# The recurrence of a hybrid RWKV-7 encoder step: woven projection passes in 12 stretches a turn instead of 21

## The chip, the core and the metric

The kernel runs on one core of a Trainium2 chip. The metric is the device time of one execution in microseconds (us). A core has five engines that run beside each other, each with its own queue: TensorE (PE) multiplies matrices, VectorE (DVE), ScalarE (ACT) and GpSimd (POOL) work elementwise, SyncE (SP) issues transfers. They wait for each other on semaphores. The median of three runs is 3962.51 us (3958.93 to 3973.31).

## The reference

One layer, two request groups (a prompt of 2048 rows, a sample of 32) and shared weights, all in float32:

```python
h = modulate(x, P["norm_mix_g"][l], sh1, sc1)
proj = h @ P["w_in"][l]                       # (2080, 1024) @ (1024, 5376)
p_r, q, k, v, gates = jnp.split(proj, [R_PROJ, R_PROJ + D_A, R_PROJ + 2 * D_A, R_PROJ + 3 * D_A], axis=-1)
y_r, s_new, last_row = rwkv7_branch(p_r, ...)
y_a = attend(q, k, v, ...)
merged = gate_r * (y_r @ P["w_br_r"][l]) + gate_a * (y_a @ P["w_br_a"][l])
x = x + g1 * (merged @ P["w_out"][l])
x = x + g2 * (jnp.square(jax.nn.relu(h2 @ P["w_ff1"][l])) @ P["w_ff2"][l])
```

The RWKV branch is a recurrence over the tokens with a 64x64 state for each of 8 heads:

```python
sa = jnp.einsum("bhvk,bhk->bhv", S, kk_t)
S = S * w_t[:, :, None, :] - sa[..., None] * (kk_t * a_t)[:, :, None, :] + v_t[..., None] * k_t[:, :, None, :]
o_t = jnp.einsum("bhvk,bhk->bhv", S, r_t)
```

## The kernel before

The stages follow each other: modulation, first norm, the 14 tiles of the projection that feed the recurrence, the recurrence, attention, merge, MLP. A projection tile is 128 output columns of `proj` for all 2080 rows. It is done in five blocks of 416 rows; a block is 24 passes, each one matmul of 128x416 (line 544), over 8 slices of the inner dimension and three products (high x high, high x low, low x high parts). So a tile is 120 passes. Each finished block is copied out of its bank by ACT (`evacuate`, line 556) and stored; two banks alternate.

The recurrence takes the prompt in 16 turns of 128 tokens (two chunks of 64) and the sample in a 17th turn of one chunk. Within a turn the tokens are solved in closed form: small matmuls of 64x64 on quarters of PE's array, with DVE, ACT and POOL copying, masking and scaling between them. PE's groups of a turn stand in a fixed order, `PE_STEPS`: ss, wa, g, kn, bon, gb, gl, gk, N2, L2, V, KtT, L4, X2, X3, BtT, y, yt, LV, Y2T, Y2, Y4T, Q2, Q3; then RH, R2, SA, rS, O, S for each of the two chunks; then OT. The ones that matter here:

- OT turns the normed output of a turn. It needs DVE's result "on". On DVE it is followed by the four operations yg, yb, yv, yr, and, in the next turn, by "ssm" (line 881), a clamp of the norms that the group ss has made.
- wa and g make decay, rate and gate inputs. kn spreads the powers of the norms; it needs POOL's step "kn" (line 1108, tile mask_lt), which needs ssm.
- L4, X2, X3, y and so on are products of the triangular solve; each result is copied out of its bank by DVE or ACT before the next group reads it. BtT turns a tile and needs no answer.
- RH needs the state. Then R2 needs DVE's sum of RH; SA needs ACT's copy of R2; rS needs nothing new; O and S need ACT's copy of SA; DVE then makes the new state from S.

The other 28 tiles of the projection are woven into this stage: 28 x 120 = 3360 passes, 198 or 199 in a turn and 180 in the last. The table `FILL_AT` holds weights: after a step that stands in it, PE's queue gets that step's share of the turn's passes (`passes` and `after` of the class `Fill`, and `fill` in `tensor_turn`). One such run of passes is called a stretch here. The same table decides at which places ACT evacuates blocks (`take`), and ACT, POOL and SP make and load the weights of the tiles to come (`his`, `los`, `loads`): a place gets the blocks that PE has done by then. Every engine's queue is written in program order; there is no scheduler.

Of the kernel before, what the change touches and what calls it, by code (L numbers as in the profile page):

```python
# [655 lines left out]
def per_chunk(*steps):  # L656
# [11 lines left out]
PE_STEPS = ["ss", "wa", "g", "kn", "bon", "gb", "gl", "gk", "N2", "L2", "V", "KtT", "L4", "X2", "X3", "BtT", "y", "yt",  # L668
            "LV", "Y2T", "Y2", "Y4T", "Q2", "Q3"] + per_chunk("RH", "R2", "SA", "rS", "O", "S") + ["OT"]

FILL_AT = {"g": 26, "kn": 36, "bon": 40, "gk": 9, "KtT": 8, "L4": 3, "X2": 8, "BtT": 5, "LV": 3, "Y2": 8, "Y4T": 5, "Q2": 8,
           ("RH", 0): 5, ("R2", 0): 5, ("rS", 0): 3, ("S", 0): 10, ("RH", 1): 5, ("R2", 1): 5, ("rS", 1): 3, ("S", 1): 50, "OT": 4}
BLOCK = 3 * KD
TILE = NB * BLOCK
FILL_TILES = IN_T - RT
# [9 lines left out]
class Fill:  # L685
# [3 lines left out]
    def __init__(self):  # L689
        total = FILL_TILES * TILE  # L690
        self.start = [c * (total - SAMPLE_FILL) // NCH for c in range(NCH + 1)] + [total]
        self.weight = sum(FILL_AT.values())
        self.his, self.los, self.loads = {(0, "W"): [1]}, {(0, LO_EARLY): [1]}, {(0, LO_EARLY): [1, 2]}
# [15 lines left out]
    def passes(self, c, step):  # L709

        done = sum(FILL_AT.get(s, 0) for s in PE_STEPS[:PE_STEPS.index(step)])
        return self.start[c] + done * (self.start[c + 1] - self.start[c]) // self.weight
# [1794 lines left out]
```

How the kernel before makes its waits and increments, by code:

```python
    def wait(self, eng, step, turn):  # L86
        eng.wait_ge(self.sem, (turn - self.base) * self.per + self.place[step])
# [1 line left out]
    def skip(self, eng, step, turn):  # L89
        at = self.place[step]
        assert at == self.last % self.per + 1, (step, at, self.last)
        self.last += 1
        eng.wait_ge(self.sem, (turn - self.base) * self.per + at - 1)
        eng.sem_inc(self.sem, 1)
# [55 lines left out]
                def step(ins):  # L150
                    n[0] += 1
                    ins.then_inc(made, 1)
                    pool.wait_ge(made, n[0])
# [45 lines left out]
            @block.tensor  # L200
            def _(pe):
                pe.wait_ge(made, k.made_total)
                pe.wait_ge(loaded, 16 * (len(VECS) + len(CROWS) + 3))
                pe.transpose(ps[:, 0:NVEC], rows[:, :], k.ident[0:NVEC, 0:NVEC])
                pe.transpose(ps[:, 128:128 + NCROW], crows[:, :], k.ident[0:NCROW, 0:NCROW]).then_inc(turned, 1)
# [1 line left out]
            @block.vector  # L207
            def _(dve):
                dve.wait_ge(turned, 1)
                dve.tensor_copy(k.vec[:, :], ps[:, 0:NVEC]).then_inc(kept, 1)
                dve.tensor_copy(k.cvec[:, :], ps[:, 128:128 + NCROW]).then_inc(kept, 1)
                dve.wait_ge(kept, 2)
                r = VROW["k_a"]
                dve.tensor_scalar(k.one_minus_ka[:, :], k.vec[:, r:r + 4], -1.0, 1.0, ALU.mult, ALU.add).then_inc(kept, 1)
# [27 lines left out]
    def make_rows(self, pe, s, par, nth):  # L242
        pe.wait_ge(self.loaded[par], 16 * nth)
        self.mod_s.wait(pe, "mod", s)
        for kk in range(KD):
```

## Time and profile before

| what | us |
|---|---|
| median of three runs (lowest, highest) | 3962.51 (3958.93, 3973.31) |
| profiled execution | 3969.37 |
| its span, first to last instruction | 3967.7 |
| PE busy in the span | 3692.9 |
| DVE, ACT, POOL busy in the span | 1811.6, 1159.6, 414.8 |

The span is one execution as the hardware profiler took it; the profiled execution's own time also has what lies around the span. The page groups instructions by line and operands. A timeline row is a run of equal instructions in order of time: start, duration from the first start to the last end, engine, line, operation, output<-inputs, shape, count, and in brackets the idle time ahead of it with what ended it. A small float32 matmul leaves two records, a projection pass one. Ends of matmuls are modelled, and a pass is shown for longer than the distance to the next; so PE's costs are read from start to start. The recurrence takes most of the time from 543 to 1680 us.

### The profile page before, as it was taken

The numbers are of one execution on the slowest core, as the hardware profiler recorded it, in microseconds if no ns is written. First come the engines' busy times: TensorE is split into PE (matmuls) and PEld (weight loads), VectorE is DVE, ScalarE is ACT, GpSimd is POOL, SyncE is SP. The second block draws the span as 40 slices with busy tenths as digits, with TensorE's granted clock in tenths as the row PEclk, the third lists the DMA queues.
The fourth block names the chain that finished last, engine by engine and source line by source line (L and its number), as shares of the span: only waits on it lengthen the run. The fifth ranks groups of instructions, "written<-read, shape, count | busy, mean of one in ns | idle before, by whom it ended". The sixth has DMA issues, their size and how long they took to land. (4 is left out here: it accounts for less than half of the span.)

```text
span 3967.7 us, 77440 instructions
## 1 busy us (share of the span) xinstructions
PE 3692.9 (93%) x32984; PEld 3111.6 (78%) x32984; DVE 1811.6 (46%) x3145; ACT 1159.6 (29%) x1959; POOL 414.8 (10%) x316
## 2 busy tenths in 40 slices
PE   6789989999999999959969995999999999999997
PEld 2389978888888888746669995777778888888886
DVE  2733334444444445458853333434454444455443
ACT  1411112222222222226631222323332333333322
POOL 1310112122212121100000000001100110000001
PEclk9999999999999999969979997999999999999999
DMA  6712221211111211250043332233334334333332
GB/s 199 233 66 68 70 68 53 65 55 61 57 60 57 63 56 55 49 195 17 17 157 117 111 104 85 81 106 85 91 103 125 93 96 138 95 96 96 112 98 67
DMA packets 491795, 359.19 MB, mean 91 GB/s; under 512 B 25024, under 2 KB 477272, under 8 KB 490464
## 3 DMA queue, kind: packets, MB, share of 16 engines
q1 hardware_dynamic: 443456, 295.24, 25.0%
q10 hardware_dynamic: 48032, 59.46, 4.5%
q8 instruction: 241, 3.95, 0.4%
q14 instruction: 66, 0.54, 0.0%
HBM read 273.30 MB, written 81.34 MB: 89 GB/s over the span
## 5 line engine op out<-in xcount | busy, mean ns | idle before, releaser
L544 PE MATMUL proj_ps<-h_hi,w_hi 128*128 128x416 f32 x1680 | 603.9, 359 | 14.9 <-POOL w_lo L529 14.8
L544 PE MATMUL proj_ps<-h_lo,w_hi 128*128 128x416 f32 x1680 | 602.6, 359 | 0.0
L544 PE MATMUL proj_ps<-h_hi,w_lo 128*128 128x416 f32 x1680 | 602.2, 358 | 0.0
L1744 PE MATMUL ff_ps<-h_hi,ff_hi 128*128 128x512 f32 x1024 | 407.2, 398 | 21.0 <-DVE ff_lo L2248 21.0
L1744 PE MATMUL ff_ps<-hidden_hi,ff_hi 128*128 128x512 f32 x1024 | 403.7, 394 | 1.8 <-DVE ff_lo L2248 1.8
L1744 PE MATMUL ff_ps<-h_lo,ff_hi 128*128 128x512 f32 x1024 | 400.6, 391 | 0.0
L1744 PE MATMUL ff_ps<-h_hi,ff_lo 128*128 128x512 f32 x1024 | 400.5, 391 | 0.0
L1744 PE MATMUL ff_ps<-hidden_lo,ff_hi 128*128 128x512 f32 x1024 | 399.3, 390 | 0.0
L1744 PE MATMUL ff_ps<-hidden_hi,ff_lo 128*128 128x512 f32 x1024 | 398.8, 389 | 0.0
L2135 ACT ACTIVATE ff_hi<-ff_raw 128x1024 fp32r<-128x1024 f32 x256 | 270.5, 1057 | 395.3 <-PE ff_ps L1744 389.2
L2248 DVE TENSOR_TENSOR ff_lo<-ff_raw,ff_hi 128x1024 fp32r<-128x1024 f32 x256 | 316.4, 1236 | 122.9 <-ACT ff_hi L2135 122.7
L544 PEld LDWEIGHTS proj_ps<-h_hi,w_hi 128*128 128x128 f32 x1680 | 315.8, 188 | 30.6 <-issue 20.4
L544 PEld LDWEIGHTS proj_ps<-h_lo,w_hi 128*128 128x128 f32 x1680 | 316.4, 188 | 18.0 <-issue 8.0
L544 PEld LDWEIGHTS proj_ps<-h_hi,w_lo 128*128 128x128 f32 x1680 | 315.9, 188 | 15.8 <-issue 6.1
L2309 DVE TENSOR_TENSOR hidden<-hidden 128x512 f32<-128x512 f32 x128 | 88.5, 692 | 365.3 <-ACT hidden L2193 365.3
L1744 PEld LDWEIGHTS ff_ps<-h_hi,ff_hi 128*128 128x128 f32 x1024 | 193.2, 189 | 70.2 <-DVE ff_lo L2248 23.4
L2319 DVE SCALAR_TENSOR_TENSOR x_blocks<-ff_ps,modulation,x_blocks 128x512 f32<-128x512 f32 x128 | 96.1, 751 | 327.2 <-PE ff_ps L1744 327.2
L1744 PEld LDWEIGHTS ff_ps<-hidden_hi,ff_hi 128*128 128x128 f32 x1024 | 192.1, 188 | 49.7 <-issue 6.1
L1744 PEld LDWEIGHTS ff_ps<-h_hi,ff_lo 128*128 128x128 f32 x1024 | 193.2, 189 | 41.1
L1744 PEld LDWEIGHTS ff_ps<-h_lo,ff_hi 128*128 128x128 f32 x1024 | 193.2, 189 | 40.5 <-issue 1.4
L1744 PEld LDWEIGHTS ff_ps<-hidden_hi,ff_lo 128*128 128x128 f32 x1024 | 192.2, 188 | 41.0
L1744 PEld LDWEIGHTS ff_ps<-hidden_lo,ff_hi 128*128 128x128 f32 x1024 | 192.3, 188 | 38.1
(306 smaller groups left out, 5582.1 us busy)
## 6 DMA issues: line engine op xcount, KB each, us to landing
ff_raw<-in_w_ff SPq DMA_DIRECT2D x256, 512.0 KB, 4.1
keep_proj<-proj_out ACTq DMA_DIRECT2D x140, 208.0 KB, 1.9
ada_w<-in_w_ada SPq DMA_DIRECT2D x24, 1024.0 KB, 5.8
w_raw<-in_w_in SPq DMA_DIRECT2D x42, 512.0 KB, 3.9
gates<-keep_proj SPq DMA_DIRECT2D x80, 208.0 KB, 2.5
keep_proj<-proj_out SPq DMA_DIRECT2D x70, 208.0 KB, 1.9
rows_mixed<-keep_proj SPq DMA_DIRECT2D x16, 896.0 KB, 5.8
x_then_x<-keep_xT SPq DMA_DIRECT2D x40, 208.0 KB, 2.5
```

What stands on the lines that cost most here:

```text
L544: mm = pe.matmul(self.ps[u][:, 0:BW], w[:, par, kk, :], a[:, kk, cols], start=(kk == 0 and j == 0), stop=(kk == KD - 1 and j == 2))
L1744: mm = pe.matmul(out, w(i), x(kt), start=(first and i == 0 and j == 0), stop=(last and i == n - 1 and j == 2))
L2135: w.hi_s.done(act.activation(w.whi[:, s % 2], w.raw[:, s % 4], ACT.Copy), s)
L2248: w.lo_s.done(dve.tensor_tensor(w.wlo[:, s % 2], w.raw[:, s % 4], w.whi[:, s % 2].bitcast(F32), ALU.subtract), s)
L2309: w.sq_s.done(dve.tensor_tensor(w.r[:, f % 2, :], w.r[:, f % 2, :], w.r[:, f % 2, :], ALU.mult), f)
L2319: w.x_s.done(dve.scalar_tensor_tensor(out=x_of(t)[:, m, :], in0=w.ps[u % 2][:, :], scalar=k.mod[:, 40 + m, 0:1], in1=x_of(t)[:, m, :], op0 ...
```

## The change

The table of weights is replaced by one with 12 entries for 21:

```diff
-FILL_AT = {"g": 26, "kn": 36, "bon": 40, "gk": 9, "KtT": 8, "L4": 3, "X2": 8, "BtT": 5, "LV": 3, "Y2": 8, "Y4T": 5, "Q2": 8,
-           ("RH", 0): 5, ("R2", 0): 5, ("rS", 0): 3, ("S", 0): 10, ("RH", 1): 5, ("R2", 1): 5, ("rS", 1): 3, ("S", 1): 50, "OT": 4}
+FILL_AT = {"kn": 54, "bon": 60, "gk": 10, "KtT": 9, "X2": 9, "LV": 4, "Y2": 10, "Q2": 9,
+           ("RH", 0): 6, ("S", 0): 11, ("RH", 1): 6, ("S", 1): 62}
```

The sum of the weights is 249 before and 250 now, so a weight is worth about 0.8 passes in both. The number of passes in a turn and the order of the small groups stay. In turn 2, for one, g 20, kn 29, bon 32, L4 2, X2 6, BtT 4, Y2 6, Y4T 4, both R2 4, both rS 2, both RH 4, S of chunk 1 40 and OT 4 become kn 42, bon 48, X2 8, Y2 8, both RH 5 and S of chunk 1 50, and nothing after g, L4, BtT, Y4T, R2, rS and OT.

On PE, from OT of the first turn (kk_scale) to kn of the second (mask_lt) there stands before, with ss, wa and g in the middle, where the brackets name the semaphores that a row waits for:

```order
L1171 MATMUL wkv_two<-two_identities,kk_scale 64x64 [waits wkv_act,wkv_dve]
L1171 MATMUL wkv_two<-two_identities,kk_scale 64x64 x15
L544 MATMUL proj_ps<-h_hi,w_lo 128x416
L544 MATMUL proj_ps<-h_hi,w_hi 128x416
L544 MATMUL proj_ps<-h_lo,w_hi 128x416
L544 MATMUL proj_ps<-h_hi,w_lo 128x416
L1195 MATMUL wkv_two<-mask_gt_outer,solve 128x2 [waits wkv_dve,front_pool]
L1195 MATMUL wkv_two<-mask_gt_outer,solve 128x2 x3
L1205 MATMUL wkv_two<-rows_mixed,w_a_up 128x128 [waits wkv_act,front_act,rows_loaded]
L1205 MATMUL wkv_two<-rows_mixed,w_a_up 128x128 x7
L1210 MATMUL wkv_two<-rows_mixed,g_up 128x128 [waits wkv_dve,front_dve]
L1210 MATMUL wkv_two<-rows_mixed,g_up 128x128 x3
```

and 20 passes behind it, ahead of kn. Now there stands in the same place:

```order
L1171 MATMUL wkv_two<-two_identities,kk_scale 64x64 [waits wkv_act,wkv_dve]
L1171 MATMUL wkv_two<-two_identities,kk_scale 64x64 x15
L1195 MATMUL wkv_two<-mask_gt_outer,solve 128x2 [waits wkv_dve,front_pool]
L1195 MATMUL wkv_two<-mask_gt_outer,solve 128x2 x3
L1205 MATMUL wkv_two<-rows_mixed,w_a_up 128x128 [waits wkv_act,front_act,rows_loaded]
L1205 MATMUL wkv_two<-rows_mixed,w_a_up 128x128 x7
L1210 MATMUL wkv_two<-rows_mixed,g_up 128x128 [waits wkv_dve,front_dve]
L1210 MATMUL wkv_two<-rows_mixed,g_up 128x128 x3
L1216 MATMUL wkv_two<-identity,mask_lt 64x128 [waits wkv_pool]
L1216 MATMUL wkv_two<-identity,mask_lt 64x128 x7
```

The four passes after OT and the 20 after g have gone to places behind kn.

On PE, from R2 of chunk 0 to O in the first turn (the first row is R2, the one that waits for DVE and ACT is SA, state,kap_rho is rS, solve,rho_bh is O) there stands before:

```order
L1188 MATMUL wkv_two<-solve 64x64 [waits wkv_dve]
L1188 MATMUL wkv_two<-solve 64x64 x7
L544 MATMUL proj_ps<-h_lo,w_hi 128x416
L544 MATMUL proj_ps<-h_hi,w_lo 128x416
L544 MATMUL proj_ps<-h_hi,w_hi 128x416
L544 MATMUL proj_ps<-h_lo,w_hi 128x416
L1188 MATMUL wkv_two<-solve 64x64 [waits wkv_dve,wkv_act]
L1188 MATMUL wkv_two<-solve 64x64 x7
L1188 MATMUL wkv_two<-state,kap_rho 64x64 x8
L544 MATMUL proj_ps<-h_hi,w_lo 128x416
L544 MATMUL proj_ps<-h_hi,w_hi 128x416
L1188 MATMUL wkv_two<-solve,rho_bh 64x64 [waits wkv_act]
```

and now:

```order
L1188 MATMUL wkv_two<-solve 64x64 [waits wkv_dve]
L1188 MATMUL wkv_two<-solve 64x64 x7
L1188 MATMUL wkv_two<-solve 64x64 [waits wkv_dve,wkv_act]
L1188 MATMUL wkv_two<-solve 64x64 x7
L1188 MATMUL wkv_two<-state,kap_rho 64x64 x8
L1188 MATMUL wkv_two<-solve,rho_bh 64x64 [waits wkv_act]
```

The four passes between R2 and SA and the two between rS and O are gone from there, in both chunks. DVE's queue is the same row for row; on ACT some evacuations stand earlier or later among the copies, and 8 of 27 makings of w_hi are at another place.

## Rows read from the trace of the kernel before

**Rows 1.** Page: busy us (share) and instructions; costliest group: busy, mean ns, idle

```profile
PE 3692.9 (93%) x32984; PEld 3111.6 (78%) x32984; DVE 1811.6 (46%) x3145; ACT 1159.6 (29%) x1959; POOL 414.8 (10%) x316
...
L544 PE MATMUL proj_ps<-h_hi,w_hi 128*128 128x416 f32 x1680 | 603.9, 359 | 14.9 <-POOL w_lo L529 14.8
```

**Rows 2.** Windows of the recurrence: length, busy of PE, PEld, DVE, ACT, POOL; PEclk, DMA

```profile
551.00:1677.00 1126.00, 1115.63 (x18983) 973.05 (x18982) 514.42 (x840) 284.98 (x534) 235.15 (x160) 1.00 0.20 57
```

**Rows 3.** Waits of PE in the same stretch: us in total, times, longest

```profile
PE wkv_two L1171 <- DVE kk_scale L869: 6.4, 15, 0.6
```

**Rows 4.** Timeline of PE: OT, g, kn; a run of passes; the next OT

```profile
881.45 1.15 PE L1171 MATMUL wkv_two<-two_identities,kk_scale 64*64 64x64 f32 x32 [0.55 <-DVE kk_scale L869]
...
885.36 1.16 PE L1210 MATMUL wkv_two<-rows_mixed,g_up 128*128 128x128 f32 x8
...
890.24 1.09 PE L1216 MATMUL wkv_two<-identity,mask_lt 128*64 128x128 f32 x16
...
940.74 0.35 PE L544 MATMUL proj_ps<-h_hi,w_hi 128*128 128x416 f32 x1
...
947.93 0.35 PE L544 MATMUL proj_ps<-h_hi,w_lo 128*128 128x416 f32 x1
948.65 1.15 PE L1171 MATMUL wkv_two<-two_identities,kk_scale 64*64 64x64 f32 x32 [0.37 <-DVE kk_scale L869]
```

**Rows 5.** Timeline of PE: L4; X2; X3; y and yt; LV

```profile
912.56 0.69 PE L1164 MATMUL wkv_two<-solve 64*64 64x64 f32 x32
...
913.76 0.69 PE L1164 MATMUL wkv_two<-solve 64*64 64x64 f32 x32
...
915.71 0.69 PE L1164 MATMUL wkv_two<-solve 64*64 64x64 f32 x32
...
917.76 1.16 PE L1164 MATMUL wkv_two<-solve 64*64 64x64 f32 x64
918.74 1.10 PE L1164 MATMUL wkv_two<-decay_and_a,kap_kh 64*64 64x64 f32 x32
```

**Rows 6.** Timeline of DVE: yg; the first mask after gb; the copy of X3

```profile
882.65 0.69 DVE L869 TENSOR_TENSOR kk_scale<-wkv_two,channel_vectors 128x512 f32<-128x512 f32 x1 [1.25 <-PE wkv_two L1171]
...
905.38 0.69 DVE L869 TENSOR_TENSOR solve<-wkv_two,mask_lt 128x512 f32<-128x512 f32 x1 [6.11 <-PE wkv_two L1177]
...
916.47 0.69 DVE L931 COPY solve<-wkv_two 128x512 f32<-128x512 f32 x1 [2.45 <-PE wkv_two L1164]
```

**Rows 7.** Timeline of POOL: the power that kn needs

```profile
885.69 1.63 POOL L1108 TENSOR_TENSOR mask_lt<-mask_lt,minus_half 128x8 f32<-128x8 f32 x1 [4.83 <-DVE mask_lt L881]
```

**Rows 8.** Timeline of PE: RH, R2 (chunk 0); RH, R2, SA, rS, O (chunk 1)

```profile
928.11 0.41 PE L1188 MATMUL wkv_two<-state,kap_rho 64*64 64x64 f32 x16
...
929.57 0.46 PE L1188 MATMUL wkv_two<-solve 64*64 64x64 f32 x16
...
935.25 0.46 PE L1188 MATMUL wkv_two<-state,kap_rho 64*64 64x64 f32 x16
...
936.60 0.46 PE L1188 MATMUL wkv_two<-solve 64*64 64x64 f32 x16
...
937.93 0.46 PE L1188 MATMUL wkv_two<-solve 64*64 64x64 f32 x16
938.22 0.63 PE L1188 MATMUL wkv_two<-state,kap_rho 64*64 64x64 f32 x16
...
939.36 0.34 PE L1188 MATMUL wkv_two<-solve,rho_bh 64*64 64x64 f32 x8
```

**Rows 9.** Timeline of ACT: the copy of R2; the copies of SA and rS

```profile
937.12 0.39 ACT L1024 ACTIVATE solve<-wkv_two 128x256 f32<-128x256 f32 x1 [4.46 <-PE wkv_two L1188]
938.46 0.82 ACT L1024 ACTIVATE solve<-wkv_two 128x256 f32<-128x256 f32 x2 [0.95 <-PE wkv_two L1188]
```

**Rows 10.** Timeline of PE in the merge stage: a wait for DVE

```profile
2146.71 0.45 PE L1744 MATMUL merge_pso<-merged_hi,merge_w_hi 128*128 128x416 f32 x1 [2.59 <-DVE merged_lo L1903]
```

**Rows 11.** Windows of the merge stage behind that wait, columns as in rows 2

```profile
2148.20:2151.50 3.30, 3.30 (x11) 3.15 (x10) 0.00 (x0) 0.00 (x0) 0.00 (x0) 0.50 0.02 6
```

## The prediction

> **What bounds the kernel now.** I read the busy line first: TensorE (PE) is busy for 3692.9 of 3967.7 us, and the projection pass (one matmul of 128x416, line 544) is its largest group [rows 1]. The change touches only the recurrence, so the second view is that stage alone: of 1126.0 us PE is busy 1115.6, at a granted clock of 1.00, which is its upper level, 2.4 GHz; DVE has 514, ACT 285, POOL 235 [rows 2]. The third is what PE waits for there: 6.4 us for DVE ahead of the step OT, in 15 waits, and for nothing else as long [rows 3]. So the order of before hides nearly every answer that the solve needs from ACT, DVE and POOL, and a turn (OT at 881.45 to OT at 948.65, 67.2 us [rows 4]) is PE's work laid end to end. There are 16 such turns and a shorter 17th for the sample. What PE saves in a turn is saved in the end, and what it has to wait is lost, as long as no other engine becomes late.
>
> **What a pass and a stretch cost.** In the run of passes behind S of chunk 1, 940.74 to 947.93 holds 38 steps: 0.189 us a pass [rows 4]. The number of passes in a turn stays (198 or 199), so they cost the same in both orders; I take them out and compare what is left at each place. A stretch between two small groups costs more than its passes: L4 to X2 takes 1.20 with two passes in it, 0.82 without them, while two groups of that kind that follow each other directly (y and yt, 917.76 to LV at 918.74) take 0.98, so 0.49 each [rows 5]. That is 0.33 us a stretch, and nine stretches a turn go: this is what the change can save.
>
> **The nine places, without their passes.** What decides at each is whether the next group's input is there.
>
> 1. After L4 and after Y4T. X2 needs older results of DVE and POOL, and Q2 one that DVE makes while Y4T runs; no new wait. -0.33 each, -0.66 a turn.
>
> 2. After OT and after g, both ahead of kn. Before, OT starts at 881.45 and kn at 890.24 [rows 4]: 8.79 with 24 passes (4.54) in it, so 4.25. kn needs POOL's power of the norms; that needs DVE's clamp, which stands in DVE's queue behind the four closing operations of the turn before (yg, yb, yv, yr), and yg needs OT. yg starts at 882.65, 1.20 after OT [rows 6]; POOL runs from 885.69 for 1.63, to 5.87 after OT [rows 7]. With no pass ahead of kn, PE is through with ss, wa and g about 4.1 after OT (g started 3.91 after it with four passes, 0.76, in between, and I take 1.0 of its 1.16 [rows 4]) and waits some 1.8 us. kn starts at 5.9: 5.9 - 4.25 = +1.65 a turn. All passes stand behind the waiting kn in PE's queue. The 42 and 48 passes that now follow kn and bon (29 and 32 before) hide nothing new: DVE already stood idle for 6.11 us until gb came [rows 6].
>
> 3. After BtT. X3 to y takes 2.05 with four passes [rows 5], 1.29 without. y needs DVE's copy of X3, 916.47 for 0.69 [rows 6], done 1.45 after X3 began; with 0.05 to be released (estimate) 1.50. +0.21.
>
> 4. After R2, in both chunks. R2 to SA is 936.60 to 937.93 with four passes [rows 8], 0.57 without. SA needs ACT's copy of R2, 937.12 for 0.39 [rows 9]; with the release it can start 0.96 after R2. +0.39, twice, +0.78. Where ACT has a block to evacuate at that moment it is a few tenths more; seven of 140 blocks now end in the passes ahead of an R2, and six did before. Two makings of w_hi stand ahead of an R2 copy with no passes left as cover, about 1 us each: +2 in all, an estimate.
>
> 5. After rS, in both chunks. SA to O is 937.93 to 939.36 with two passes [rows 8], 1.05 without. ACT's copy of SA starts 0.53 after SA and takes about 0.39 (two copies in 0.82 [rows 9]); O can start at 0.97. -0.08, twice, -0.16.
>
> **The stretches that grow.** S of chunk 1 gets 50 passes for 40. OT waited 0.37 there for DVE [rows 4]; that wait goes: -0.37. RH of chunk 0 gets 5 for 4: it took 1.46 to R2 where chunk 1 took 1.35 with as many passes [rows 8], so half of the fifth lies in a wait: -0.1. The others grow by one or two passes inside cover that is there already. The evacuations on ACT and the making of the next weights on ACT and POOL have a whole tile of 120 passes and stay ahead; if that cover went, PE would wait at the first pass of a tile, and no row has such a wait in this stage.
>
> **The sum.** A turn: -0.66 + 1.65 + 0.21 + 0.78 - 0.16 - 0.37 - 0.1 = +1.35 us; 16 turns, +21.6. The sample's turn has one chunk, and its kn is among the 16: -0.66 + 0.21 + 0.39 - 0.08, about -0.1. The first turn starts cold and now has kn ahead of its first pass: between 0 and +1.6, taken as +1. With the two w_hi the sum is about +24. The profiled execution took 3969.4 us, 6.9 above the median of the runs, 3962.5: so 3993 in its terms and 3986 in the median's. A measurement of this kernel tells 0.5%, 20 us, from no change, and the forecast lies just above that.
>
> What no row shows is PE in these waits themselves. At kn the ends are -0.2 a turn (no wait, a little saved) and +1.65; I take the upper one, for POOL's row is the nearest, and nothing that it hangs on is moved. At R2 they are -0.29 (0.28 for the group alone, SA at 937.93 to rS at 938.22 [rows 8]) and +0.39, and I take the upper one for ACT's row.
>
> **The rivals.**
>
> A. The clock falls in the new wait. In a later stage PE waited 2.59 us for DVE until 2146.71 [rows 10], and from 2148.2 to 2151.5 it ran at a granted clock of 0.50, 1.2 GHz [rows 11]. In the new order about 4 us of small groups and a wait of 1.8 follow each other in every turn. A drop of that length costs half of it, 1.7 us; in each of 16 turns that is +27 more: 4013. For it speaks that row. Against it: the wait is a third shorter, the small groups never lowered the clock in this stage [rows 2], and a turn that loses 1.7 us need not lose it again in the next. The Trainium skill, page TensorE: Matmul & The Clock Gate, section Why this matters for your kernels, warns of idle gaps between bursts of matmuls for this reason; the row agrees for 2.59 us, and none here shows 1.8.
>
> B. Nothing is bare: the answers of the other engines come inside the small groups, kn's above all. Then each place saves its stretch: kn -0.2, L4 and Y4T -0.66, BtT -0.3, R2 -0.6, rS -0.6, OT's wait -0.37, RH -0.1; -2.8 a turn, -45, so 3917, faster. It decides as soon as all new waits of a turn are under 2.8 us; I count 1.8 + 0.5 + 1.4 + 0.4 = 4.1. Against it stand the 5.87 of POOL, the 0.96 of ACT and the 1.50 of DVE, each from rows 6 to 9. The Trainium skill, page TensorEngine Tiling (Array Packing), section Key Properties, says that a change of tiling mode drains TensorE. By it g's stretch, full rows on both sides, saves hardly anything and OT's only half, which is the -0.2 here; by the row of L4 it would be -0.66, and B would end at 3910. My own sum is the same by both, as kn waits for POOL either way.
>
> C. Only kn waits as I say and the rest is covered: 1.65 - 0.66 - 0.3 - 0.6 - 0.6 - 0.37 - 0.1 = -1.0 a turn, 3947, no change that can be told. Against it: rows 6 and 9. Between C and my sum lie cases in which the round trips are some tenths shorter than counted.
>
> **Chances.** My sum 0.62; with its errors, a few tenths a turn or some 8 us, two thirds of that lies over +20 us. A, in many turns, 0.17. Between C and my sum 0.13, a third of it over +20. B or C in full 0.08, of which 0.05 is faster. Slower by over 0.5%: 0.41 + 0.17 + 0.04 = 0.62; within 0.5%: 0.21 + 0.09 + 0.03 = 0.33; faster: 0.05. The range goes from a quarter of my sum to nearly all of A: 3968 to 4010.
>
> **What would show it.** In the profile after, PE waits for POOL's mask_lt (the power) ahead of kn's matmuls (L1216) 16 times for 1.5 to 2 us; SA's groups (L1188) wait for ACT 33 times for 0.6 to 0.7 and O's for 0.2; y waits for DVE 17 times for 0.5; OT waits no more; DVE's idle time until gb grows; a turn is 68.5 us, a pass still 0.189. A granted clock under 1.00 in the stage would be A. A turn under 67 us, or a kn that starts within 5.5 us of OT, would prove me wrong.

## The result and the profile after

The changed kernel takes 3992.05 us (median of 4 runs, 3991.17 to 3995.57), the kernel before in the same comparison 3962.69 (4 runs, 3958.93 to 3973.31): a ratio of 1.0070, 95% interval 1.0055 to 1.0086, so 22 to 34 us slower. The forecast was 3986, slower. The two profiled executions, 3969.37 and 3991.17, differ by 21.8. In these two traces the stage itself, from the start of ss in the first turn to the start of OT in the last, takes 1133.8 us before (543.39 to 1677.21) and 1156.5 after (543.84 to 1700.39): +22.7.

The page's line of engines and the window of the recurrence answer to [rows 1, 2]; the columns are the same.

```profile
PE 3671.8 (92%) x32984; PEld 3122.2 (78%) x32984; DVE 1813.2 (45%) x3145; ACT 1163.3 (29%) x1959; POOL 415.0 (10%) x316
...
551.00:1700.00 1149.00, 1091.81 (x18973) 981.48 (x18972) 516.83 (x840) 286.81 (x534) 235.32 (x160) 1.00 0.19 56
```

PE does the same 32984 matmuls and is busy for 21 us less, in a span that is 22 us longer: 57 us stand idle in the stage, where it was 10. DVE, ACT and POOL do what they did. The granted clock is still 1.00, at the upper level, in this window and in each stretch of 10 us within it.

The waits of PE in that stretch, against the one row of [rows 3]:

```profile
PE wkv_two L1216 <- POOL mask_lt L1108: 25.7, 16, 1.6
PE wkv_two L1188 <- ACT solve L1024: 20.5, 33, 2.1
PE wkv_two L1164 <- DVE solve L931: 6.1, 17, 0.6
```

kn waits for POOL's power 16 times, SA for ACT's copy 33 times, y for DVE's copy 17 times; the wait ahead of OT is gone. That is 52 us of new waits; what no longer costs (the stretches and the wait ahead of OT) pays back somewhat over half of it.

PE's timeline of turn 5 shows the places: OT, g, kn; L4 with X2 as one row of 64; X3; y with yt; R2, SA, O; and the next OT. It answers to [rows 4, 5, 8].

```profile
818.48 1.15 PE L1171 MATMUL wkv_two<-two_identities,kk_scale 64*64 64x64 f32 x32
...
821.63 1.16 PE L1210 MATMUL wkv_two<-rows_mixed,g_up 128*128 128x128 f32 x8
824.40 1.09 PE L1216 MATMUL wkv_two<-identity,mask_lt 128*64 128x128 f32 x16 [1.61 <-POOL mask_lt L1108]
...
852.36 1.16 PE L1164 MATMUL wkv_two<-solve 64*64 64x64 f32 x64
...
854.99 0.69 PE L1164 MATMUL wkv_two<-solve 64*64 64x64 f32 x32
...
856.50 1.16 PE L1164 MATMUL wkv_two<-solve 64*64 64x64 f32 x64 [0.35 <-DVE solve L931]
...
867.61 0.46 PE L1188 MATMUL wkv_two<-solve 64*64 64x64 f32 x16
868.58 0.46 PE L1188 MATMUL wkv_two<-solve 64*64 64x64 f32 x16 [0.50 <-ACT solve L1024]
...
869.54 0.34 PE L1188 MATMUL wkv_two<-solve,rho_bh 64*64 64x64 f32 x8
...
886.54 1.15 PE L1171 MATMUL wkv_two<-two_identities,kk_scale 64*64 64x64 f32 x32
```

kn starts 5.92 after OT, and its row names POOL. POOL's own row, with DVE's clamp and the first mask after gb (to be held against [rows 6, 7]), says when that answer was there:

```profile
822.71 1.64 POOL L1108 TENSOR_TENSOR mask_lt<-mask_lt,minus_half 128x8 f32<-128x8 f32 x1 [6.29 <-DVE mask_lt L881]
...
822.48 0.15 DVE L881 TENSOR_SCALAR mask_lt<-wkv_two 128x8 f32<-128x8 f32 x1
...
845.00 0.69 DVE L869 TENSOR_TENSOR solve<-wkv_two,mask_lt 128x512 f32<-128x512 f32 x1 [9.62 <-PE wkv_two L1177]
```

POOL ends at 824.35, 5.87 after OT as in the kernel before, and kn starts 0.05 later. DVE made the clamp no later than before; PE only came sooner. DVE then stands idle for 9.62 us until gb.

The long wait among SA's 33 is in turn 13. The two rows of PE are R2 and SA; those of ACT are what stands in its queue between them.

```profile
1417.30 0.46 PE L1188 MATMUL wkv_two<-solve 64*64 64x64 f32 x16
1419.84 0.46 PE L1188 MATMUL wkv_two<-solve 64*64 64x64 f32 x16 [2.08 <-ACT solve L1024]
...
1417.47 0.52 ACT L556 ACTIVATE proj_out<-proj_ps 128x416 f32<-128x416 f32 x1 [2.56 <-PE proj_ps L544]
...
1418.46 1.06 ACT L525 ACTIVATE w_hi<-w_raw 128x1024 fp32r<-128x1024 f32 x1 [0.47 <-ACT proj_out L556]
1419.42 0.37 ACT L1024 ACTIVATE solve<-wkv_two 128x256 f32<-128x256 f32 x1
```

ACT takes up the evacuation of a block and the making of w_hi first, since they stand ahead of R2's copy in program order, and the copy that SA needs starts 2.1 us after R2.

### The profile page after: what moved, and what is told of

Read it like the earlier page. It is cut to its first block and busy times, and to the rows that moved or that the text cites. A ratio compares the mean times of both kernels' runs of the same rounds, so it can differ in the third digit from the quotient of the medians.

```text
span 3989.3 us, 77440 instructions
## 1 busy us (share of the span) xinstructions
PE 3671.8 (92%) x32984; PEld 3122.2 (78%) x32984; DVE 1813.2 (45%) x3145; ACT 1163.3 (29%) x1959; POOL 415.0 (10%) x316
```

## Experiments

Each kernel was timed against the kernel before on the same chip. The first four share its runs (median 3963.88), so do the next two (3966.87) and the last two (3965.16); kernels that don't share them are compared by their ratios. The traces allow a closer comparison, of the stage alone. Outside of it the kernels are the same, and yet the ten traces differ there: the stage starts between 539.9 and 543.8 us, and behind it follow 2281.6 to 2290.4 us. So the length of the stage is given with each experiment (1133.8 before, 1156.5 in the changed kernel); it comes from one execution each.

**The wait ahead of kn alone.** g and kn get their stretches back, the rest of the changed table stays:

```diff
-FILL_AT = {"kn": 54, "bon": 60, ...
+FILL_AT = {"g": 26, "kn": 28, "bon": 60, ...
```

> The changed table with g's stretch back: 20 of kn's 42 passes stand ahead of kn again, all else as in the changed kernel. My theory (the loss is uncovered answers, kn's the largest): PE's wait for POOL ahead of kn (25.7 us in 16 waits) goes to zero, OT to kn without passes falls from 5.92 to about 4.15, 1.75 less in 16 turns, so 28 us less than the changed kernel: about 3964, no change against before. Rival 1 (the loss is ACT's evacuations and weight making that fall ahead of the copies of R2, kn's wait is hidden later in the turn): at most 5 us less, 3987 to 3992.

Measured: 3959.71, ratio 0.9991 (0.9981 to 1.0001). Against the changed kernel's 1.0070 that is 31 us less, for 25.7 us of waits; the stage takes 1130.4 in the trace, 26.1 less. Its waits of PE:

```profile
PE wkv_two L1188 <- ACT solve L1024: 20.4, 33, 2.1
...
PE wkv_two L1164 <- DVE solve L931: 6.1, 17, 0.6
```

kn's line is gone and the others stand as they were. So this one wait is the whole loss of the change, within the uncertainty; the other places and the grown stretches come out about even (the stage is 3.4 us shorter than before). One thing was not expected. In turn 13 SA waits as in the changed kernel, and this time the clock fell; the window behind it has columns as in [rows 2].

```profile
1395.25 0.46 PE L1188 MATMUL wkv_two<-solve 64*64 64x64 f32 x16 [2.07 <-ACT solve L1024]
...
1395.80:1399.00 3.20, 3.20 (x81) 3.05 (x78) 0.70 (x2) 0.74 (x2) 0.00 (x0) 0.50 0.02 5
```

**The waits ahead of SA alone.** Both R2 get their stretches back:

```diff
-           ("RH", 0): 6, ("S", 0): 11, ("RH", 1): 6, ("S", 1): 62}
+           ("RH", 0): 6, ("R2", 0): 5, ("S", 0): 11, ("RH", 1): 6, ("R2", 1): 5, ("S", 1): 52}
```

> The changed table with the stretches after R2 back (4 passes each, taken from S of chunk 1, which keeps 42). My theory: R2 to SA without passes falls from 0.97 (1.16 and 1.04 on the mean with ACT's evacuations in the way) to 0.58 to 0.62, so 0.4 to 0.5 in 33 chunks, 13 to 17 us less than the changed kernel: 3975 to 3979, still slower than before. Rival 1 (most of the loss is at R2): 20 us less or more, 3972 or under. Rival 2 (each stretch costs more than it covers): no gain, 3992 or over.

Measured: 3978.84, ratio 1.0034 (1.0023 to 1.0045); by the ratios 14 us less than the changed kernel, with 16 us less of waits:

```profile
PE wkv_two L1216 <- POOL mask_lt L1108: 25.7, 16, 1.6
...
PE wkv_two L1188 <- ACT solve L1024: 4.3, 7, 1.4
```

R2 to SA is 0.59 without its passes in the median, as before. kn's wait did not move: the two losses are independent. The stage takes 1146.0 in the trace, only 10.6 less: blocks that ACT now evacuates behind its copy of R2 stand ahead of its copy of SA, and five of the seven waits that are left, 2.8 of the 4.3 us, are ahead of O.

**The two stretches that cover nothing.** The kernel before, without those after L4 and Y4T; their passes go to X2 and Q2:

```diff
-... "KtT": 8, "L4": 3, "X2": 8, ... "Y4T": 5, "Q2": 8,
+... "KtT": 8, "X2": 11, ... "Q2": 13,
```

> The kernel before with only the stretches after L4 and Y4T gone (their passes go to X2 and Q2): the two places where the next group's input was ready. My theory: 0.3 us saved at each, 0.6 a turn, 17 turns, 10 us less than before: about 3952, and no new wait of PE at X2 or Q2. Rival 2 (a stretch costs nothing but its passes, the passes beside it only move): 3962, no difference at L4 to X2 and Y4T to Q2 once the passes are taken out.

Measured: 3951.25, ratio 0.9969 (0.9958 to 0.9981): 12.3 us faster than the kernel before, 0.36 for each of 34 stretches (0.33 was forecast). By the rows a stretch costs 0.31: both places go from 0.82 without their passes to 0.51, 10.4 us in all. The stage takes 1119.4, 14.5 less; of the other 4 us some 2 lie in the first turn, outside of the two places. Its rows of PE: L4 with X2, Y4T with Q2, each now one group of 64 as y and yt are; and the one wait, that of before:

```profile
838.37 1.16 PE L1164 MATMUL wkv_two<-solve 64*64 64x64 f32 x64
...
849.52 1.16 PE L1164 MATMUL wkv_two<-solve 64*64 64x64 f32 x64
...
PE wkv_two L1171 <- DVE kk_scale L869: 6.4, 15, 0.6
```

So the change's idea holds by itself: between two of these groups of 64x64, where no answer is awaited, a stretch is pure cost.

**Why kn waits.** If it is DVE's order, and not POOL's 1.64 us or PE's speed, then the changed table with the clamp moved in DVE's queue ahead of yg must have no wait at kn. The clamp of the next turn is put ahead of DVE's wait for OT (shown in part; it also gets a semaphore of its own, on which POOL waits):

```diff
+        if ahead:
+            self.clamp(dve, turn + 1)
         p.wait(dve, "OT", turn)
...
-        p.wait(dve, "ss", turn)
-        op(dve.tensor_scalar(k.knorm[0:T, :], self.raw_bank[5][0:T, 0:NH], 1e-24, None, ALU.max), "ssm")
+        if turn == 1:
+            self.clamp(dve, turn)
```

> The changed kernel with DVE's clamp of the norms put ahead of the four closing operations of the turn before (yg, yb, yv, yr); the table is the changed one. My theory (kn waits because the clamp stands behind these four in DVE's queue): POOL's power ends about 4.0 after OT instead of 5.87, kn starts about 4.1 after OT, PE's wait for POOL falls from 1.6 to under 0.2 in each of 16 turns, about 27 us less than the changed kernel: 3965. DVE's chain to gb comes 0.9 later, inside its slack. Rival 3 (POOL's power itself, 1.63 us, or its own queue holds kn): kn stays at 5.9 after OT, 3992.

Measured: 3961.65, ratio 0.9995 (0.9986 to 1.0005), 30 us less than the changed kernel; the stage takes 1130.5, 26.1 less. The rows are OT, g and kn on PE, the clamp on DVE, the power on POOL.

```profile
809.91 1.15 PE L1179 MATMUL wkv_two<-two_identities,kk_scale 64*64 64x64 f32 x32
...
813.06 1.16 PE L1218 MATMUL wkv_two<-rows_mixed,g_up 128*128 128x128 f32 x8
814.15 1.09 PE L1224 MATMUL wkv_two<-identity,mask_lt 128*64 128x128 f32 x16
...
812.08 0.17 DVE L865 TENSOR_SCALAR mask_lt<-wkv_two 128x8 f32<-128x8 f32 x1 [3.69 <-PE wkv_two L1203]
...
812.32 1.63 POOL L1116 TENSOR_TENSOR mask_lt<-mask_lt,minus_half 128x8 f32<-128x8 f32 x1 [4.48 <-DVE mask_lt L865]
```

DVE clamps as soon as ss is done, POOL is through at 813.95, 4.04 after OT, and kn follows g at 4.24 without a wait. So the lost time lay in the operations that stood ahead of the clamp in DVE's queue and need OT. Of these PE's g waits for the first, yg, and it starts as early as before, 3.15 after OT.

**Together.** The clamp ahead, and stretches only where they cover an answer: X2 11, BtT 5, both R2 5, none at g, L4, LV, Y4T, rS and OT; 14 stretches.

```diff
-FILL_AT = {"kn": 54, "bon": 60, "gk": 10, "KtT": 9, "X2": 9, "LV": 4, "Y2": 10, "Q2": 9,
-           ("RH", 0): 6, ("S", 0): 11, ("RH", 1): 6, ("S", 1): 62}
+FILL_AT = {"kn": 54, "bon": 56, "gk": 10, "KtT": 9, "X2": 11, "BtT": 5, "Y2": 10, "Q2": 9,
+           ("RH", 0): 6, ("R2", 0): 5, ("S", 0): 11, ("RH", 1): 6, ("R2", 1): 5, ("S", 1): 53}
```

> DVE's clamp ahead of the closing operations, and a table of 14 stretches that keeps those that cover an answer (BtT, both R2 back) and drops those that cover none (g, OT, L4, LV, Y4T, both rS). My theory adds up per place: against the kernel with the clamp first (3961.7) 0.2 at y, 0.38 to 0.5 at each R2, 0.3 at LV, a turn of about 65.4: 23 us less, 3938; against before -24. Rival 2 (the price of a stretch is the same at all places, 0.33, and counts more than cover): 14 stretches for 12 make it slower than the kernel with the clamp first, 3970.

Measured: 3937.59, ratio 0.9937 (0.9914 to 0.9959), so 16 to 34 us faster than the kernel before; the stage takes 1109.9, 23.9 less, where 24 was expected. Of PE's waits for ACT this is left, one ahead of SA and six ahead of O, where ACT has a block to evacuate and rS's stretch is no longer there to cover it:

```profile
PE wkv_two L1196 <- ACT solve L1032: 5.3, 7, 1.6
```

This version beats both kernels.

**Together, with LV's stretch kept.** The same with LV 4, X2 9 and S of chunk 1 51:

```diff
-... "X2": 11, "BtT": 5, "Y2": 10, ... ("S", 1): 53}
+... "X2": 9, "BtT": 5, "LV": 4, "Y2": 10, ... ("S", 1): 51}
```

> The same with LV's stretch kept (15 stretches, 3 passes there). My theory: at LV the next group's inputs (ACT's copy of yt, DVE's copy of y) are there 1.9 after y began, about when LV ends, so the stretch covers nothing and costs 0.3 in each of 17 turns: 3943, 5 us more than without it. Rival 4 (without the stretch Y2T waits for ACT's copy of yt, above all where ACT evacuates a block just then): equal or faster with it, 3938 or under.

Measured: 3946.96, ratio 0.9955 (0.9941 to 0.9969), 9 us slower than the version without it where 5 were expected. LV to Y2T takes 1.23 without its passes in the median against 0.99, times 17 is 4.1: the stretch covers nothing, as expected, and costs 0.24. A part of the rest is a wait ahead of OT that the shorter stretch behind S uncovers:

```profile
PE wkv_two L1179 <- DVE kk_scale L875: 2.8, 15, 0.2
```

The remaining 2 to 3 us are within the uncertainty of the two ratios; the stage takes 1118.2, 8.3 more.

**ACT's copy first.** In the changed kernel, SA's worst waits came from evacuations ahead of ACT's copies. Here the copies of R2, SA and rS are put ahead of them:

```diff
-                    wait_pe((step, c))
+                    p.wait(act, (step, c), turn)
                     f(halves(self.chunk_of(out, c)), self.out_chunk(slot, c), ACT.Copy, (name, c))
+                    take((step, c))
```

> The changed kernel, but in ACT's queue the copies of R2, SA and rS stand ahead of the block evacuations and the making of w_hi that fall at these places. My theory: R2 to SA takes 0.97 in every chunk (in the changed kernel 1.16 on the mean in chunk 0 and 1.04 in chunk 1, up to 2.54), so 4 us less than the changed kernel, 3988; what the evacuations cost there is that and no more. Rival 1 (ACT's evacuations are a main cause): 10 us less or more, 3982 or under.

Measured: 4000.01, ratio 1.0091 (1.0074 to 1.0107), some 8 us slower than the changed kernel where 4 less was expected: a miss. The stage takes 1165.4, 8.8 more. R2 to SA is 0.97 at all 33 places, as meant. But the evacuation is now ahead of SA's copy, which O needs, and stands there with less cover. The waits of the whole stage, then the rows of one such place, in turn 7, PE's (R2, SA, rS, O, two passes) and ACT's, and the window behind it:

```profile
PE wkv_two L1189 <- ACT solve L1024: 25.6, 50, 1.3
PE wkv_two L1217 <- POOL mask_lt L1109: 24.1, 15, 1.6
...
1005.63 0.46 PE L1189 MATMUL wkv_two<-solve 64*64 64x64 f32 x16
1006.59 0.46 PE L1189 MATMUL wkv_two<-solve 64*64 64x64 f32 x16 [0.50 <-ACT solve L1024]
1006.87 0.63 PE L1189 MATMUL wkv_two<-state,kap_rho 64*64 64x64 f32 x16
1008.80 0.34 PE L1189 MATMUL wkv_two<-solve,rho_bh 64*64 64x64 f32 x8 [1.29 <-ACT solve L1024]
...
1010.87 0.55 PE L544 MATMUL proj_ps<-h_hi,w_hi 128*128 128x416 f32 x1
1011.22 0.55 PE L544 MATMUL proj_ps<-h_lo,w_hi 128*128 128x416 f32 x1
...
1006.44 0.51 ACT L556 ACTIVATE proj_out<-proj_ps 128x416 f32<-128x416 f32 x1
...
1007.42 1.06 ACT L525 ACTIVATE w_hi<-w_raw 128x1024 fp32r<-128x1024 f32 x1 [0.47 <-ACT proj_out L556]
1008.38 0.64 ACT L1024 ACTIVATE solve<-wkv_two 128x256 f32<-128x256 f32 x2
...
1009.40:1012.60 3.20, 3.20 (x46) 2.99 (x39) 0.85 (x2) 0.00 (x0) 0.00 (x0) 0.50 0.02 4
```

The waits for ACT grow from 20.5 to 25.6 us, and behind this place the clock falls to 0.50, 1.2 GHz: passes follow each other at 0.35 there (1010.87 to 1011.22) and not 0.189. The same happens in turn 13 (1425.8 to 1429.0), at some 1.7 us each (half of 3.4). A third fall, from 1654.5 to 1657.7, is of another kind: it comes ahead of kn of the sample's turn, behind the turning of the state, and costs nothing, for kn starts 5.92 after OT there as in the other turns: the slower groups only fill the 1.6 us that PE waits for POOL elsewhere. 5.1 more of waits for ACT and 3.4 of clock are +8.5, and the stages differ by 8.8. So the block's work on ACT isn't saved by this other place in the queue; it has to stand where a stretch covers it.

**The same in the version put together.**

```diff
-                    wait_pe((step, c))
+                    p.wait(act, (step, c), turn)
                     f(halves(self.chunk_of(out, c)), self.out_chunk(slot, c), ACT.Copy, (name, c))
+                    take((step, c))
```

> The same reordering of ACT in the kernel with 14 stretches and the clamp first (3937.6). My theory: PE's waits for ACT there (5.3 us in 7 waits) go, 3 to 5 us less: 3933. If moving the evacuations back makes a later copy or PE's next block late: 3938 or over.

Measured: 3938.83, ratio 0.9939 (0.9922 to 0.9955), the same as without it by these ratios, which can't tell 5 us. The waits for ACT do fall, from 5.3 us:

```profile
PE wkv_two L1197 <- ACT solve L1032: 2.7, 3, 0.9
```

That is 2.6 us, half of what was expected: three waits ahead of O are left. The stage takes 1105.9 in the trace, 4.0 less, of which 1.2 lie in the first turn.

## Why the prediction was right

The mechanism is the one forecast: a stretch between two small groups can cost a third of a microsecond beside its passes, the change saves that where no answer is awaited, and ahead of kn, at y and at both SA it uncovers an answer that costs more. Not all nine places had this price to save: those after OT and g had none. Each place without its passes, from the rows above and those of the same form in the other turns (medians):

| place | before | forecast | after |
|---|---|---|---|
| L4 to X2, Y4T to Q2 | 0.82 | 0.49 | 0.51 |
| OT to kn | 4.25 | 5.9 | 5.92 |
| X3 to y | 1.29 | 1.50 | 1.51 |
| R2 to SA | 0.59 | 0.96 | 0.97 |
| SA to O | 1.05 | 0.97 | 0.97 |

- **L4 and Y4T:** -0.62 a turn for -0.66. The third experiment shows the saving by itself.
- **kn:** +1.67 for +1.65. The first experiment shows that it is the largest term, and the fourth that it hangs on DVE's queue. The working had one number wrong that did not matter: PE without passes is through with g 4.24 after OT (fourth experiment), not 4.1, so the wait is 1.6 and not 1.8. 4.24 is what the kernel before has there without its passes, so g's stretch and that after OT together saved nothing when they went. OT to g is 3.15 without passes in both kernels, and g to kn is 1.09 without a stretch (fourth experiment) and 4.88 - 20 x 0.189 = 1.10 with one [rows 4]. The Trainium skill, page TensorEngine Tiling (Array Packing), section Key Properties, says that a change of tiling mode drains TensorE. The rows agree: a price is seen between two groups of 64x64 (L4 and X2, Y4T and Q2, LV and Y2T), and none between OT and g or between g and kn. That the drain is the cause of the price is not shown by itself.
- **R2 and w_hi:** the two terms together were 0.39 x 33 + 2 = 14.9 us. Over all 33 places the means of R2 to SA went from 0.62 (chunk 0) and 0.60 (chunk 1) to 1.13 and 1.03, above the median of 0.97, since ACT is late by more than its copy at some places, as in turn 13; that is 0.51 x 17 + 0.43 x 16 = 15.6. The term was 0.7 us too small. (The 1.16 and 1.04 of the expectations are the means of turns 2 to 15.)
- **X3, rS, OT's wait, RH:** +0.22, -0.16, -0.45 and -0.16 for +0.21, -0.16, -0.37 and -0.1.
- **A turn:** with the two w_hi spread over 16 turns the forecast was +1.35 + 0.13 = +1.48. The mean of turns 2 to 15, ss to ss, went from 67.29 to 68.76, +1.47.
- **The first turn** was taken as +1 and came out at -2.4 (71.33 to 68.98), the one term with the wrong sign. No closing operations of an earlier turn stand ahead of the clamp there, so kn had nothing to wait for; its row, with g ahead of it, has no wait. And the granted clock rose from 0.50 to 1.00 close to 549, where before it had done so between 550 and 551, though the turn began 0.45 later; so more of the turn ran at the upper level. That took 1.0 us off g to kn, and it can't be put down to the change: in the third experiment, whose order is that of before up to L4, the clock rose as early, and g to kn is shorter by the same 1.0. The rest, -1.4, is the other places of the turn, Q2 to Q3 (-0.6) and S to OT (-0.7) above all.
- **The sample's turn** was counted at -0.1 and its kn, +1.55, and came out at +2.4 (52.9 to 55.4).

```profile
547.65 1.75 PE L1210 MATMUL wkv_two<-rows_mixed,g_up 128*128 128x128 f32 x8
549.33 1.09 PE L1216 MATMUL wkv_two<-identity,mask_lt 128*64 128x128 f32 x16
...
548.00:549.00 1.00, 1.00 (x6) 1.00 (x6) 1.00 (x2) 0.00 (x0) 0.00 (x0) 0.54 0.00 0
549.00:550.00 1.00, 1.00 (x16) 0.88 (x16) 0.06 (x1) 0.91 (x1) 0.00 (x0) 1.00 0.00 0
```

The sum, +24, stands against +22.7 for the stage in the traces. The medians differ by 29, and the forecast 3986 is 6 below. The traces can't account for these 6. The executions of one kernel differ by more than that: the 45 of before that were timed beside the experiments go from 3956.6 to 3971.4, and with the granted clock (3968.7 on the mean of six at 0.965, 3961.3 of eight at 0.968). Why the clock differs among them stays open.

**The rivals.** A (the clock) did not come at kn: 16 waits of 1.6 us at a granted clock of 1.00. But its mechanism is real nearby: the first, fourth and seventh experiments show it. B and C fall with kn's, SA's and y's rows; these waits are shorter than the signs that the prediction named (0.50 at SA for 0.6 to 0.7, 0.35 at y for 0.5, none at O for 0.2), since a row counts them from the modelled end of the group before, while from start to start the places came out as forecast. The version put together is near what B would have needed: cover where an answer is late, and no stretch elsewhere.

## What to carry to other kernels

A filler between two dependent groups can have a price (here 0.24 to 0.31 us beside its own passes between groups of 64x64, and nothing after OT and g) and a cover; read both from start to start before merging fillers, and drop only those whose next group has its input already. Where a merged filler uncovers a wait, follow the releaser back through the other engines' queues: here the time lay not in the slow step (POOL's power) but in the operations ahead of the clamp in DVE's order, and moving that one small operation was worth 26 to 30 us. Work that is put ahead of an answer in a queue needs cover of its own; to swap the two can just move the wait to the next answer, as in the seventh experiment.

## What the runs showed of the hardware

The clock does not answer to the longest wait alone. One wait of 2.07 us ahead of SA was followed by 0.50 in the first experiment, and one at the same place by a like window in the fourth; in the changed kernel 2.08 at the same place was not (the window behind it):

```profile
1419.80:1423.00 3.20, 3.11 (x102) 2.90 (x103) 0.85 (x2) 0.77 (x2) 0.00 (x0) 1.00 0.02 5
```

In the seventh, waits of 0.50 and 1.29 us with small groups between and behind them were followed by a fall in turns 7 and 13. In turn 10 the same groups with the same two waits were not; the row of O there and the window as far behind it as that of turn 7:

```profile
1218.04 0.34 PE L1189 MATMUL wkv_two<-solve,rho_bh 64*64 64x64 f32 x8 [1.29 <-ACT solve L1024]
...
1218.60:1221.80 3.20, 3.20 (x69) 2.78 (x60) 1.27 (x3) 0.00 (x0) 0.00 (x0) 1.00 0.01 3
```

1.61 at kn, with long runs of passes on both sides of its small groups, was never followed by one. So equal rows were followed by a fall at one time and not at another; what decides is not settled by these runs.

The price of a stretch depends on its neighbours: 0.31 between L4 and X2 and between Y4T and Q2, 0.24 between LV and Y2T, all groups of 64x64; nothing between OT and g, 0.01 between g and kn.
